# Exponentials kept in the scores' bank: the softmax of block one's attention goes through PSUM instead of SBUF

### What is the reference?

```python
def causal_block_probs(qb, k, q_start, bias=None):
    s = jnp.einsum('bqhd,bkhd->bhqk', qb, k, preferred_element_type=jnp.float32)
    if bias is not None:
        s = s + bias
    qpos = q_start + jnp.arange(qb.shape[1])
    kpos = jnp.arange(k.shape[1])
    s = jnp.where(kpos[None, :] <= qpos[:, None], s, -jnp.inf)
    return jax.nn.softmax(s, axis=-1)
...
def differential_attention(q1, q2, k1, k2, v, lam):
    """(softmax(q1 k1^T) - lam * softmax(q2 k2^T)) v, causal. v: (B, S, H, 2*Dh)."""
...
        a = causal_block_probs(q1b, k1, start) - lam * causal_block_probs(q2b, k2, start)
        return jnp.einsum('bhqk,bkhd->bqhd', a.astype(v.dtype), v)
```

### What was edited?

In the narrow way the exponential is written back to the scores' PSUM bank instead of SBUF; the product with the inverse sum reads that bank and writes the SBUF tile that the exponential wrote before. Since the bank is now read last by that product, the next scores wait for it and no longer for the masked read. The wait for the transposes moves from ScalarE to VectorE, for steps without a mask only; the wide way of block two keeps its operands and its waits.

```diff
@@ pair_T
                     if scored[0] is not None:
-                        e, o = scored[0]
-                        T.eng.wait_ge(SEM[e], done(e, ph, "read", o, 1))
-                    scored[0] = ("V" if j["mask"] is not None else "A", s)
+                        T.eng.wait_ge(SEM[scored[0][0]], done(*scored[0]))
+                    if not way["wide"]:
+                        scored[0] = ("V", ph, "probs", s)
+                    else:
+                        scored[0] = ("V" if j["mask"] is not None else "A", ph, "read", s, 1)
@@ pair_V
                     V.eng.reciprocal(r, den).then_inc(vector_done, V.one())
                     V.eng.wait_ge(vector_done, V.n)
+                    if j["mask"] is None and not way["wide"] and is_pair(steps, s - RT - 1):
+                        V.eng.wait_ge(tensor_done, done("T", ph, "turn", s - RT - 1, 1))
                     for x, head in enumerate(j["heads"]):
                         pb = way["probs"](b + x, j["n"])
+                        eb = pb if way["wide"] else psum[SCORES[x]][:, 0:j["n"]]
                         if head["factor"] is None:
-                            V.eng.tensor_scalar(pb, pb, r[:, x:x + 1], None, ALU.mult).then_inc(vector_done, V.one())
+                            V.eng.tensor_scalar(pb, eb, r[:, x:x + 1], None, ALU.mult).then_inc(vector_done, V.one())
                         else:
-                            V.eng.tensor_scalar(pb, pb, r[:, x:x + 1], head["factor"], ALU.mult, ALU.mult).then_inc(vector_done, V.one())
+                            V.eng.tensor_scalar(pb, eb, r[:, x:x + 1], head["factor"], ALU.mult, ALU.mult).then_inc(vector_done, V.one())
@@ pair_A
-                    if j["mask"] is None and is_pair(steps, s - RT - 1):
+                    if way["wide"] and j["mask"] is None and is_pair(steps, s - RT - 1):
                         A.eng.wait_ge(tensor_done, done("T", ph, "turn", s - RT - 1, 1))
...
-                        A.eng.activation(pb, pb if j["mask"] is not None else psum[SCORES[x]][:, 0:j["n"]], ACT.Exp, bias=mn, scale=-1.0,
+                        bank = psum[SCORES[x]][:, 0:j["n"]]
+                        A.eng.activation(pb if way["wide"] else bank, pb if j["mask"] is not None else bank, ACT.Exp, bias=mn, scale=-1.0,
```

### Where does the old version spend its time?

One profiled execution on the slowest core, in us unless ns is written; L12 is line 12 of the kernel. 1 busy time (PEld: TensorE's weight loads), 2 busy tenths in 40 slices (PEclk: granted clock), 3 DMA queues, 4 the chain that ended last, 5 costly groups with the idle time before them and its releaser, 6 DMA issues.

```text
span 1987.9 us, 25834 instructions
## 1 busy us (share of the span) xinstructions
PE 1815.2 (91%) x10196; PEld 1463.2 (74%) x10196; DVE 734.7 (37%) x1591; ACT 878.6 (44%) x1542; POOL 937.0 (47%) x408
## 2 busy tenths in 40 slices
PE   5898999989789999789789999999999798889998
PEld 4667887867578878678544577888878686669986
DVE  4433223145432222464455425344311343344431
ACT  3655444345644443333324534444422255556653
POOL 3644676865356657333102023444434161138876
PEclk9999999999889999899875999999999899999999
DMA  5425997543169964222100022333323431126654
GB/s 192 148 86 182 305 308 264 170 149 127 64 208 304 307 240 166 69 85 85 43 0 1 1 85 64 88 103 99 92 80 105 102 106 43 43 85 170 182 160 146
DMA packets 257402, 261.36 MB, mean 131 GB/s; under 512 B 11123, under 2 KB 201811, under 8 KB 251011
## 3 DMA queue, kind: packets, MB, share of 16 engines
q1 hardware_dynamic: 256867, 258.61, 41.2%
q10 hardware_dynamic: 416, 1.11, 0.1%
HBM read 258.66 MB, written 1.05 MB: 131 GB/s over the span
## 4 chain that ended last, share of the span: by engine, by line
PE 78%; DVE 8%; ACT 5%; DMA 5%; issue 2%; POOL 1%; SPq 1%; ACTq 0%; DVEq 0%
PE bank L347 21%; PE bank L348 20%; PE bank L349 20%; PE bank L1382 2%; PE bank L719 2%; PE bank L1031 2%; PE bank L742 2%; ACT weights_high L334 1%; ACT work L1149 1%; PE bank L1001 1%; PE bank L1733 1%; DMA work<-in_ada_w 1%; PE bank L727 1%; DVE work L1110 1%; DMA weights<-in_hyb_w_in 1%
## 5 line engine op out<-in xcount | busy, mean ns | idle before, releaser
L341 POOL TENSOR_TENSOR weights_low<-weights,weights_high 128x1024 fp32r<-128x1024 f32 (+1 forms) x388 | 918.5, 2384 | 939.4 <-ACT weights_high L334 938.9
L334 ACT ACTIVATE weights_high<-weights 128x1024 fp32r<-128x1024 f32 (+1 forms) x388 | 401.0, 1045 | 477.1 <-PE bank L349 143.1
L347 PE MATMUL bank<-normed_features_high,weights_high 128*128 128x256 f32 (+1 forms) x1408 | 444.7, 316 | 13.3 <-DVE normed_features_low L454 6.7
L348 PE MATMUL bank<-normed_features_high,weights_low 128*128 128x256 f32 (+1 forms) x1408 | 439.4, 312 | 0.0
L349 PE MATMUL bank<-normed_features_low,weights_high 128*128 128x256 f32 (+1 forms) x1408 | 439.3, 312 | 0.0
L347 PE MATMUL bank<-weights_high,normed_features_high 128*128 128x512 f32 (+4 forms) x752 | 294.1, 391 | 34.9 <-POOL weights_low L341 10.8
L347 PEld LDWEIGHTS bank<-normed_features_high,weights_high 128*128 128x128 f32 x1408 | 272.2, 193 | 65.6 <-issue 35.4
L349 PEld LDWEIGHTS bank<-normed_features_low,weights_high 128*128 128x128 f32 x1408 | 272.0, 193 | 14.0
L348 PEld LDWEIGHTS bank<-normed_features_high,weights_low 128*128 128x128 f32 x1408 | 272.3, 193 | 13.6
L348 PE MATMUL bank<-weights_high,normed_features_low 128*128 128x512 f32 (+4 forms) x752 | 278.5, 370 | 0.0
L349 PE MATMUL bank<-weights_low,normed_features_high 128*128 128x512 f32 (+4 forms) x752 | 278.4, 370 | 0.0
(11 more groups left out here) (296 smaller groups left out, 2054.1 us busy)
## 6 DMA issues: line engine op xcount, KB each, us to landing
work<-in_ada_w SPq DMA_DIRECT2D x48, 1024.0 KB, 8.2
weights<-in_ffn_w_up SPq DMA_DIRECT2D x44, 1024.0 KB, 6.2
weights<-in_ffn_up SPq DMA_DIRECT2D x44, 1024.0 KB, 6.0
weights<-in_ffn_w_down SPq DMA_DIRECT2D x20, 1024.0 KB, 5.0
weights<-in_ffn_down SPq DMA_DIRECT2D x20, 1024.0 KB, 5.0
weights<-in_diff_w_qkv SPq DMA_DIRECT2D x12, 1024.0 KB, 5.1
weights<-in_hyb_w_in SPq DMA_DIRECT2D x11, 1024.0 KB, 5.4
weights<-in_odd_w_in SPq DMA_DIRECT2D x9, 1024.0 KB, 5.3
```

The costliest lines, as they stand in the source:

```text
L334: A.eng.activation(high(whigh[:, m % HIGHS, :]), raw(wslot[:, u % SLOTS, :]), ACT.Copy).then_inc(scalar_done, A.one(("A", "high", m)))
L341: G.eng.tensor_tensor(raw(wlow[:, u % SLOTS, :]), raw(wslot[:, u % SLOTS, :]), high(whigh[:, m % HIGHS, :]).bitcast(F32), ALU.subtract).th ...
L347: T.eng.matmul(out_, lh, rh, start=first, stop=False)
L348: T.eng.matmul(out_, ll, rh, start=False, stop=False)
```

### How long did it take before?

| what | value |
|---|---|
| median of 3 runs | 1992.14 us (1991.78 to 1992.41) |
| the profiled execution: its time, its span | 1989.65 us, 1987.9 us |
| TensorE (PE) busy | 1815.2 us, 91% of the span |
| VectorE (DVE), ScalarE (ACT), GpSimd (POOL) busy | 734.7, 878.6, 937.0 us |
| mean granted TensorE clock | 0.942 of full speed |
| block one's pair steps, layer 0 | 78 to 164 us of the span |
| block one's pair steps, layer 1 | 451 to 537 us of the span |

### What was predicted before the run?

TensorE was taken to run dense matmuls woven with attention, stalled in places by the chain from masked read to product. Saving 5 to 8 us and adding 7 to 10 sums near zero, leaning +2: 1994 us, range 1985 to 2004.

### Faster or slower?

Change in run time: +0.95%.

The changed kernel took 2010.78 us (median of 4 runs, 2007.95 to 2012.32) where the kernel before took 1991.96 us: a ratio of 1.0095, with a 95% interval of 1.0078 to 1.0113. It is slower by 19 us, 0.95%, and outside the predicted range.

A forecast was written before the change was run, and what follows sets the result against it.

The forecast's parts named there:

- What the change removes: VectorE's SBUF-to-SBUF product: reading PSUM it takes about 0.29 us for 128 columns, 0.42 for 256, freeing 15 to 18 us.
- What that is worth: On the path that sets the end: 1 to 2 us at three or four collisions, 2 us of TensorE's wait; 5 to 8 us.
- What the change adds: Next step's scores no longer run under exponential and product: 0.5 to 0.7 us at about 15 short steps, 7 to 10 us.
- way to a slower time: Products held behind VectorE's other work stall TensorE 0.6 us in nearly all 32 steps, collisions mostly covered already: about 2006 us.

### Why was the prediction wrong?

**The main cause.** The change makes the next scores wait for VectorE's product instead of its masked read. That wait makes TensorE stand (wait with nothing to do) at a few of the 32 attention steps of block one, and matmuls behind the longer stands run at the half clock. With the wait alone added to the kernel before, and all data left in SBUF, the ratio to the time of the kernel before was 1.0143 (1.0096 to 1.0189); the whole change gave 1.0095 (1.0078 to 1.0113). With the old way (data in SBUF, next scores after the masked read) put back at 13 of the 32 steps, those whose products the seven longest stands waited for and the ones right behind them, it was 1.0001 (0.9989 to 1.0013). Compared matmul by matmul, the two profiles drift apart by 8.6 us from 76 to 165 us and by 13.3 us from 440 to 580 us, where block one's attention runs, and by under 1 us in sum elsewhere.

**What the change removes: the mechanism was right, the size a little high.** The prediction said that a product reading PSUM would no longer be held up beside GpSimd, and would free 15 to 18 us of VectorE. It assumed 0.29 us for such a product of 128 columns and 0.42 us for 256. Measured in layer 0: 0.347 and 0.480 us, where the mean for 128 columns had been 0.855. None of the 64 products of both layers took more than 0.54 us, 25 of them while GpSimd was at work, and all together went from 40.3 to 26.1 us, so 14 us. The Trainium skill, "SBUF — State Buffer", section "Who interferes with whom", says that VectorE in a mode with two ports and GpSimd block each other for a whole instruction; the trace agrees: in the kernel before, 15 products took over 0.6 us (up to 2.43 us), and each ended within 0.15 us of the end of a GpSimd instruction; with PSUM as the source there is none.

**What that is worth: mis-sized.** The prediction put 5 to 8 us of it on the path that sets the end. One wait shrank as it said, by 2.2 us (5.63 to 3.43 us, ahead of a transpose). But the kernel with the old way at 13 steps has nearly all of the freed time too (its products take 28.0 us) and only equals the kernel before: its interval leaves a net gain of at most 0.11%, 2.2 us. That is net of what its 19 longer waits cost, and its trace has 1.5 us of waiting for products; so the gain itself, an estimate from these two numbers, is under 4 us. That TensorE mostly had dense matmuls to do, a step ahead, where products were held up, is argued and not shown by a run.

**What the change adds: wrong in shape.** The prediction charged the latency of the scores, 0.5 to 0.7 us at some 15 short steps, 7 to 10 us. The trace has 12 us more of waiting ahead of the scores (5.4 to 17.4 us), of which seven stands of 0.6 to 4.0 us make up most. They are not the latency of four matmuls. In four of the seven, 11.7 us, other work stood ahead of the chain. At the first, the exponential stood in ScalarE's queue behind a DMA's weight slice, its high part (1.06 us) and a table load (1.28 us), and TensorE inherited the 4.03 us. The other three, 4.4 us near the end of layer 1, are short steps as the prediction meant them, but there the whole chain from masked read to product is exposed, up to 2.44 us, and not four matmuls. With the change made at the seven steps ahead of these stands alone, the ratio was 1.0106 (1.0068 to 1.0145), the whole loss. In the kernel before, TensorE could run one step ahead of the product: early scores let it go on with the dense matmuls behind them in its queue. Elsewhere the wait costs little: with the old way at the 13 steps the other 19 kept the longer wait, 1.5 us of it in the trace, at a ratio of 1.0001. The prediction's way to a slower time, products held behind other work, was the right one, but it spread it over nearly all steps at 0.6 us each. That its 32 steps at 0.6 us come to 19 us, the size of the loss, is luck: 11 waits add 12 us, and the clock makes up the rest.

**The term that was missing: the clock.** The prediction counted a stand at its length and put the clock at nothing, without a reason. In the two profiles TensorE's busy time went from 1815.2 to 1831.3 us with the same 10196 matmuls, 16.1 of the 22.6 us of the span; net of what was gained elsewhere, its idle time grew by the remaining 6.5 us only. (In the two stretches in which the loss arises it is 14.3 and 7.7 us.) Behind the first stand (4.03 us, in the first steps of layer 0) the dense matmuls took 0.63 instead of 0.39 us, the lower clock level, for about 5 us. With the three longest stands filled by transposes of the identity, and the waits left as they were, those stretches ran at a granted clock of 1.00 instead of 0.74, 0.77 and 0.87, and the ratio fell to 1.0049 (1.0022 to 1.0075). About half of the fall in the third stretch lay ahead of its stand, and what caused that half is open. The Trainium skill, "TensorE: Matmul & The Clock Gate", section "What's actually happening", states the two levels and that the array falls to the lower when it has been idle; the trace agrees (0.23 us between dense matmuls, then 0.43 us). The kernel before shows such a fall too, so it could have been counted: 0.74 over 500 to 520 us, the stretch with its 5.63 us wait.

**One expectation of the experiments fell as well.** With the old way at the seven steps ahead of the stands it was to be nearly as fast as before, and the ratio was 1.0072 (1.0044 to 1.01). VectorE takes its work in order, so the late product of one step makes the next step's masked read and product late too, and the stand moved there (3.09 us for 4.03). A stand is not tied to one wait: it lasts until the chain has caught up.

**What stays open.** How much of the loss is the stands and how much the clock behind them is known from one profile of each kernel (6.5 and 16.1 us over the whole span), and the runs of the kernel with filled stands scatter over 17 us; that the clock has the larger part is likely, not shown by an interval.

### What carries over to other kernels?

When a buffer's last reader moves from an early to a late operation of a chain, do not charge the next writer's own latency alone: look at what stands in the queues of the engines on the chain (a DMA that is awaited, a table load, another stage's work), for the writer inherits all of it wherever they are behind. Where TensorE has nothing else to do, the whole chain counts. Then charge the matmuls behind the longer stands at the half clock (here behind stands of 2.1 to 4.0 us). And a stall on an engine that is off the path is worth only what TensorE waits for it, and the half clock behind that wait; the rows of TensorE's waits and of the granted clock tell both before anything is built.

### What did the runs show of the hardware?

- Stands of 2 to 4 us were followed by stretches of half clock: 0.50 over 82 to 88.5 us with a stand of 4.03 us that ended at 83.4 us, 0.50 over 133.1 to 143 us behind one of 2.55 us, 0.51 over 543.5 to 549.5 us behind one of 2.44 us. Useless transposes in the stands kept the clock at 1.00 over 77 to 90 and 128 to 150 us.
- A product on VectorE with its source in PSUM is slower alone (480 against 351 ns for 128x256 float32) and was not held up beside GpSimd: of 64 products, 25 ran while GpSimd was at work, and none took more than 536 ns, where the ones from SBUF had reached 2.43 us.
